# The seven decay levels of an HGRN2 head: one block of matmuls instead of seven spread over the projection

### What does this kernel compute?

```python
f = lb + (1.0 - lb) * jax.nn.sigmoid(chunks(f_logit))
qh = jax.nn.silu(chunks(q)) * (HGRN_HEAD_DIM ** -0.5)
kh = 1.0 - f
vh = chunks(i)
gh = jnp.log(f)
...
    b = jnp.cumsum(gc, axis=-2)
    diff = b[:, :, :, None, :] - b[:, :, None, :, :]
    decay = jnp.exp(jnp.where(causal[None, None, :, :, None], diff, -jnp.inf))
    attn = jnp.einsum('bhtk,bhsk,bhtsk->bhts', qc, kc, decay)
    o = jnp.einsum('bhts,bhsv->bhtv', attn, vc) + jnp.einsum('bhtk,bhkv->bhtv', qc * jnp.exp(b), state)
...
o_h = rmsnorm(o_h, hgrn_norm_g[l]) * jax.nn.silu(og_h.astype(jnp.float32).reshape(B, S, HGRN_HEADS, HGRN_HEAD_DIM))
```

### Which lines change?

Before each scaling, DVE copies the q of the odd blocks and the k of the even blocks, which are the only columns a level's mask keeps, into a tensor of its own for that level; the scalings of q and k become one operation on 128x256. DVE no longer waits for PE inside the levels. PE does all levels, the upper product and the cross product of a head after k-tile 29, in one block. The transposes of q and f move from k-tile 19 to 17, behind the attention values, and the output transpose from k-tile 6 of the next head to 7, ahead of the attention transposes, in another PSUM bank. The masking of all levels by DVE comes after the block.

```diff
@@ -224,16 +224,20 @@
         ks = carve(TB, P)
         vs = carve(TB, DH)
         qkT = carve(2, T)
+        prob_at = at[0]
         prob = carve(2, 3 * P)
         probT = carve(2, 3 * P)
+        lev_x = [work[:, prob_at + n * T:prob_at + (n + 1) * T] for n in range(LEVELS - 1)]
         es = carve(TB, 3 * P)
         qrow = carve(TB, HW)
         orow = carve(TB, HW)
         irow = carve(TB, HW)
         qT = carve(T)
         fT = carve(T)
-        qp = carve(T)
-        kq = carve(T)
+        qk = carve(2, T)
+        qp, kq = qk[:, 0, :], qk[:, 1, :]
+        k0 = carve(T)
+        lev_x.append(carve(T))
         tot = carve(T)
...
+        def level_pair(size):
+
+            n = T // (2 * size)
+            return bass.AP(qk.tensor, qk.offset + size, [qk.ap[0], [2 * size, n], [T - size, 2], [1, size]])
+
         merged = norm_g[:, 0:TB * CH].rearrange("p (b n) -> p b n", b=TB)
...
                 act.wait_ge(ohT_ready, i + 1)
-                nc.scalar.activation(ohT[:, i, :], bank_t[:, 0:T], ACT.Copy).then_inc(ohT_done, 1)
+                nc.scalar.activation(ohT[:, i, :], bank_o[:, T:2 * T], ACT.Copy).then_inc(ohT_done, 1)
...
 
@@ -673,9 +682,9 @@
                 nc.scalar.activation(qT, bank_t[:, 0:T], ACT.Copy, scale=Q_SCALE).then_inc(qT_copied, 1)
                 hi(7)
                 hi(8)
+                act.wait_ge(level_mm, i + 1 + ONE)
+                nc.scalar.activation(crossT, bank_t[:, 0:P], ACT.Copy).then_inc(cross_copied, 1)
                 hi(9)
-                act.wait_ge(level_mm, i * 9 + 9 + ONE)
-                nc.scalar.activation(crossT, bank_t[:, 0:P], ACT.Copy).then_inc(cross_copied, 1)
             for i in range(HEADS):
...
                     pe.wait_ge(staged, i * 5 + 5)
-                    pe.wait_ge(ohT_done, i + ONE)
+                    pe.wait_ge(cross_copied, i + ONE)
...
                     pe.wait_ge(qkT_copied, i + 1)
-                    pe.wait_ge(lev_read, i + ONE)
+                    pe.wait_ge(lev_read, i * TB + ONE)
...
                     pe.wait_ge(prob_ready, i * 4 + 4 + ONE)
-                    pe.wait_ge(oh_ready, i * 2 + ONE)
+                    pe.wait_ge(ohT_done, i + ONE)
...
                         for k in range(3):
@@ -891,27 +900,22 @@
                             last = nc.tensor.transpose(bank_t[:, a * T + b * P:a * T + (b + 1) * P], src[:, b, :], ident)
                     last.then_inc(qfT_ready, 1)
 
-                def h_level(lv):
-                    def go():
-                        if lv == 0:
-                            pe.wait_ge(qT_copied, i + 1)
-                            pe.wait_ge(oa_lo_ready, i + 1)
-                        pe.wait_ge(level_ops, i * 8 + max(lv, 1))
-                        if lv == LEVELS + 1:
-                            nc.tensor.matmul(bank_t[:, 0:P], kq[:, 0:P], qp[:, P:T], start=True, stop=True)\
-                                .then_inc(level_mm, 1)
-                            return
+                def h_levels():
+                    pe.wait_ge(qT_copied, i + 1)
+                    pe.wait_ge(oa_lo_ready, i + 1)
+                    pe.wait_ge(level_ops, (i + 1) * (LEVELS + 2))
+                    for lv in range(LEVELS):
+                        k_lv, q_lv = (k0, qT) if lv == 0 else (lev_x[lv - 1], lev_x[lv - 1])
                         for b in range(TB):
-                            if lv == LEVELS:
-                                last = nc.tensor.matmul(levp[:, lv, b * P:(b + 1) * P], kq[:, b * P:(b + 1) * P],
-                                                        qp[:, b * P:(b + 1) * P], start=True, stop=True)
-                                continue
                             for h in range(2):
                                 t = slice(b * P + h * HB, b * P + (h + 1) * HB)
-                                last = nc.tensor.matmul(levh[h * HB:(h + 1) * HB, lv, b * HB:(b + 1) * HB], kq[:, t],
-                                                        (qT if lv == 0 else qp)[:, t], start=True, stop=True)
-                        last.then_inc(level_mm, 1)
-                    return go
+                                nc.tensor.matmul(levh[h * HB:(h + 1) * HB, lv, b * HB:(b + 1) * HB], k_lv[:, t], q_lv[:, t],
+                                                 start=True, stop=True)
+                    for b in range(TB):
+                        t = slice(b * P, (b + 1) * P)
+                        nc.tensor.matmul(levp[:, LEVELS, t], lev_x[LEVELS - 1][:, t], lev_x[LEVELS - 1][:, t],
+                                         start=True, stop=True)
+                    nc.tensor.matmul(bank_t[:, 0:P], kq[:, 0:P], qp[:, P:T], start=True, stop=True).then_inc(level_mm, 1)
 
...
                     for b in range(TB):
-                        last = nc.tensor.transpose(bank_t[:, b * P:(b + 1) * P], oh[:, b, :], ident)
+                        last = nc.tensor.transpose(bank_o[:, T + b * P:T + (b + 1) * P], oh[:, b, :], ident)
                     last.then_inc(ohT_ready, 1)
 
 
-                return ({7: [a_transpose], 9: [a_scores], 15: [a_probT], KD + 1: [a_values],
-                         KD + 3: [h_transpose], KD + 5: [h_level(0), h_level(1)], KD + 7: [h_level(2)],
-                         KD + 8: [h_level(3)], KD + 9: [h_level(4)], KD + 11: [h_level(5)],
-                         KD + 12: [h_level(6)], KD + 13: [h_level(7)], KD + 15: [h_level(8)]},
-                        {2: [h_values], 6: [h_outT]})
+                return ({7: [a_transpose], 9: [a_scores], 15: [a_probT], KD + 1: [a_values, h_transpose],
+                         KD + 13: [h_levels]},
+                        {2: [h_values], 7: [h_outT]})
 
...
             for i in range(HEADS):
@@ -1264,8 +1266,9 @@
                     .then_inc(oa_lo_ready, 1)
                 dve.wait_ge(qT_copied, i + 1)
                 link(nc.vector.tensor_scalar(fT, bank_t[:, T:2 * T], lbs[:, 1:2], lbs[:, 0:1], ALU.mult, ALU.add))
-                link(nc.vector.scalar_tensor_tensor(qp, bank_t[:, 0:T], Q_SCALE, fT, ALU.mult, ALU.mult))
-                nc.vector.tensor_scalar(kq, fT, -1.0, 1.0, ALU.mult, ALU.add).then_inc(level_ops, 1)
+                nc.vector.scalar_tensor_tensor(qp, bank_t[:, 0:T], Q_SCALE, fT, ALU.mult, ALU.mult)
+                nc.vector.tensor_scalar(k0, fT, -1.0, 1.0, ALU.mult, ALU.add).then_inc(level_ops, 1)
+                link(nc.vector.tensor_scalar(kq, fT, -1.0, 1.0, ALU.mult, ALU.add))
                 lo(6)
                 totals = fT
                 off = 0
@@ -1273,34 +1276,29 @@
                     size = 1 << (lv - 1)
                     blocks = T // size
                     pairs = totals.rearrange("p (n a) -> p n a", a=2)
-                    q_odd = qp.rearrange("p (n a s) -> p n a s", a=2, s=size)[:, :, 1, :]
-                    k_even = kq.rearrange("p (n a s) -> p n a s", a=2, s=size)[:, :, 0, :]
-                    dve.wait_ge(level_mm, i * 9 + (lv + 1) + ONE)
-                    if lv == 1:
-                        dve.wait_ge(level_ops, i * 8 + 1)
-                    link(nc.vector.tensor_tensor(q_odd, q_odd, bc(pairs[:, :, 0:1], [P, blocks // 2, size]), ALU.mult))
+                    active = level_pair(size)
+                    x = lev_x[lv - 1].rearrange("p (n a s) -> p n a s", a=2, s=size)[:, :, ::-1, :]
+                    nc.vector.tensor_copy(x, active).then_inc(level_ops, 1)
                     if lv < LEVELS:
                         nxt = tot[:, off:off + blocks // 2]
-                        link(nc.vector.tensor_tensor(nxt, pairs[:, :, 0], pairs[:, :, 1], ALU.mult))
+                        nc.vector.tensor_tensor(nxt, pairs[:, :, 0], pairs[:, :, 1], ALU.mult)
                         off += blocks // 2
-                    nc.vector.tensor_tensor(k_even, k_even, bc(pairs[:, :, 1:2], [P, blocks // 2, size]), ALU.mult)\
-                        .then_inc(level_ops, 1)
+                    ins = nc.vector.tensor_tensor(active, active, bc(pairs.unsqueeze(3), [P, blocks // 2, 2, size]), ALU.mult)
+                    if lv < LEVELS:
+                        link(ins)
+                    else:
+                        ins.then_inc(level_ops, 1)
                     totals = nxt
                     if lv == 3:
                         lo(7)
-                    dve.wait_ge(level_ops, i * 8 + (lv + 1))
-                    if lv == LEVELS - 1:
-
-                        for b in range(TB):
-                            ins = nc.vector.tensor_tensor(lev[:, :, b * HB:(b + 1) * HB], levh[:, :, b * HB:(b + 1) * HB],
-                                                          lev_mask, ALU.mult)
-                            if b == TB - 1:
-                                ins.then_inc(lev_read, 1)
-                            else:
-                                link(ins)
 
                 lo(8)
-                dve.wait_ge(lev_read, i + 1 + ONE)
+                dve.wait_ge(level_mm, i + 1 + ONE)
+                for b in range(TB):
```

(4 more changed lines are left out.)

### What did one profiled run look like?

The page is one execution under the profiler, slowest core; times in us unless marked ns, Lnnn a source line. Parts: engine busy times, 40 slices in busy tenths (PEclk is TensorE's granted clock), DMA queues, the critical chain, the costliest instruction groups (busy, mean ns, idle before and its releaser), DMA issues.

```text
span 1682.2 us, 22633 instructions
## 1 busy us (share of the span) xinstructions
PE 1311.3 (78%) x9374; PEld 903.5 (54%) x9374; DVE 572.2 (34%) x949; ACT 363.2 (22%) x494; POOL 10.8 (1%) x44
## 2 busy tenths in 40 slices
PE   5999999999999999875674775755755856756754
PEld 4887777777777888652351442532522522523521
DVE  6347666767567565410200100100200201002003
ACT  3343334434443334210010010010100000000100
POOL 0000000000000000000000000000000000000000
PEclk9999999999999999988898897987988987988978
DMA  6555545555545575869999999999999999999995
GB/s 236 186 178 161 161 151 163 163 151 151 168 157 176 182 261 189 324 271 427 426 404 427 426 417 427 424 429 423 428 425 426 416 424 430 412 429 425 426 427 207
DMA packets 150206, 527.24 MB, mean 313 GB/s; under 512 B 11136, under 2 KB 76944, under 8 KB 116496
## 3 DMA queue, kind: packets, MB, share of 16 engines
q1 hardware_dynamic: 145136, 524.09, 79.2%
q10 hardware_dynamic: 5024, 2.49, 0.5%
HBM read 524.46 MB, written 2.10 MB: 313 GB/s over the span
## 4 chain that ended last, share of the span: by engine, by line
PE 61%; DMA 30%; DVE 5%; issue 2%; ACT 1%; SPq 1%; DVEq 0%; ACTq 0%
DMA wslot<-in_w 30%; PE pair L821 12%; PE pair L823 11%; PE pair L822 11%; PE pair L1076 10%; PE four L1052 7%; PE four L1106 3%; PE pair L1094 3%; DVE w_lo L1180 1%; PE four L911 1%; ACT gates L747 1%; DMA norm_g<-in_mix_norm_g 1%; DVE norm_g L1295 1%; SPq L490 0%; PE pair L1018 0%
## 5 line engine op out<-in xcount | busy, mean ns | idle before, releaser
L1076 PE MATMUL pair<-wslot,gates 128*32 128x256 f32 x4096 | 316.1, 476 | 238.8 <-DMA wslot<-in_w 221.2
L1076 PEld LDWEIGHTS pair<-wslot,gates 128*32 128x32 f32 x4096 | 177.5, 136 | 381.7 <-issue 334.7
L821 PE MATMUL pair<-w_hi,act_hi 128*128 128x512 f32 x672 | 274.7, 409 | 1.8 <-DVE w_lo L1180 1.8
L1180 DVE TENSOR_TENSOR w_lo<-wslot,w_hi 128x2048 fp32r<-128x2048 f32 x108 | 246.3, 2287 | 67.9 <-ACT w_hi L574 67.4
L823 PE MATMUL pair<-w_hi,act_lo 128*128 128x512 f32 x672 | 263.3, 392 | 0.0
L822 PE MATMUL pair<-w_lo,act_hi 128*128 128x512 f32 x672 | 262.4, 391 | 0.0
L574 ACT ACTIVATE w_hi<-wslot 128x2048 fp32r<-128x2048 f32 x108 | 206.5, 1913 | 197.8 <-DMA wslot<-in_w_in 103.0
L1479 DVE SCALAR_TENSOR_TENSOR oT<-oT,pair 128x128 f32<-128x128 f32 x32 | 9.2, 288 | 638.4 <-ACT oT L757 638.4
L1094 PE MATMUL pair<-wslot,oT 128*32 128x512 f32 x1024 | 121.9, 603 | 32.9 <-ACT oT L759 18.6
L821 PEld LDWEIGHTS pair<-w_hi,act_hi 128*128 128x128 f32 x672 | 126.4, 188 | 32.5 <-issue 6.9
L823 PEld LDWEIGHTS pair<-w_hi,act_lo 128*128 128x128 f32 x672 | 126.4, 188 | 27.9
(11 more groups left out here) (203 smaller groups left out, 825.9 us busy)
## 6 DMA issues: line engine op xcount, KB each, us to landing
wslot<-in_w SPq DMA_DIRECT2D x192, 2048.0 KB, 19.2
wslot<-in_w_in SPq DMA_DIRECT2D x44, 1024.0 KB, 5.0
wslot<-in_w_in SPq DMA_DIRECT2D x128, 256.0 KB, 3.6
wslot<-in_w_out SPq DMA_DIRECT2D x16, 1024.0 KB, 5.0
wslot<-in_w_br_attn SPq DMA_DIRECT2D x8, 1024.0 KB, 5.0
wslot<-in_w_br_hgrn SPq DMA_DIRECT2D x8, 1024.0 KB, 5.0
resid<-in_x SPq DMA_DIRECT2D x4, 1024.0 KB, 7.6
result<-resid SPq DMA_DIRECT2D x4, 512.0 KB, 2.8
```

The source lines that it names most:

```text
L821: nc.tensor.matmul(dst[:, b, :], xh, wh, start=(k == first), stop=False)
L1076: last = nc.tensor.matmul(hp[c * SL:(c + 1) * SL, 0:2 * P], xg[:, kk, q * SL:(q + 1) * SL], wslot[:, 2 * half:2 * half + 2, k * CH + c * P ...
L1180: nc.vector.tensor_tensor(w_lo[:, u % UNITS], w_raw[:, u % UNITS], w_hi[:, u % UNITS].bitcast(F32), ALU.subtract)\
```

### How fast was the old version?

| | |
|---|---|
| time, median of 3 runs | 1684.62 us (1683.2 to 1684.8) |
| profiled execution, its time and its span | 1684.12 us, 1682.2 us |
| one head, 264.6 to 318.3 us: PE, DVE and ACT busy | 53.46, 36.19 and 22.13 us of 53.70 |
| all heads, 120 to 550 us: PE busy, granted clock, DMA share | 428.00 us of 430.00, 1.00, 0.52 |
| DVE operation on 128x256, two tensors in (L1267) | 425 ns |
| the same with one tensor in, 128x256 (L1268), one call | 0.29 us |
| DVE at work on one unit of weights (L1180) | 2287 ns |

### What did the forecast say?

PE was taken to bound the eight heads, busy 428.0 of 430.0 us, so its savings should come off the end: 1684.6 - 13.2 (breaks) - 2.0 (waits) + 0.5 (small waits) = 1669.9 us, range 1665.5 to 1677.

### What happened to the run time?

The edit saved 1.3% of the run time.

| | before | after |
|---|---|---|
| time, median of 4 runs each | 1684.71 us | 1663.93 us (1662.48 to 1665.34) |
| ratio, 95% interval | | 0.9873 [0.9858, 0.9887] |
| profiled execution, its span | 1682.2 us | 1663.5 us |
| 120 to 550 us: PE busy, granted clock | 428.00 us, 1.00 | 430.00 us, 1.00 |

What follows compares the result with a forecast made beforehand.

Steps and rivals of the forecast that it cites:

- the wait for the low part of the weights: Next head's first unit: PE's 0.25 us wait per head goes as DVE gets there earlier, another 2.0 us saved.
- The size of a 64-column break: Level tasks in the projection: entry and exit cost 0.33 us each; five fewer a head save 13.2 us over eight heads.
- Gathering the 128-column tasks brings next to nothing.: Transposes, upper and cross product: these tasks show hardly any entry and exit cost, so gathering them brings next to nothing.
- DVE's new work and a block that might wait: DVE's levels: about 1.0 us each where 0.9 was busy; level 7 ends about 1 us before PE reaches k-tile 29.
- small waits: An allowance of 0.5 us taken off the gain; the block of levels itself should hardly wait.
- The strongest case on the other side: DVE's copies and scalings take 1.6 us a level, PE stands about 3 us per head before the block: 1693 us.

### Why was the prediction right in kind and 6 us short?

The forecast was 1669.9 us, with a range of 1665.5 to 1677; the kernel went from 1684.71 to 1663.93 us, 1.6 us below the range. A break is a place where small tasks of PE stand between the projection's matmuls; the cost of a task is the distance it puts between the last matmul ahead of it and the second behind it, less two ordinary spacings (0.46 us). Two steps of the forecast failed: the cost of a break was measured only to the second matmul behind it, so that gathering tasks seemed worth next to nothing (2.8 us missed), and the wait for the low part of the weights was sized by the profile's wait (1.9 us missed). The main cause was named rightly: PE sets the pace in the eight heads, and every entry into small matmuls whose weights fill 64 columns of its array and exit from them costs it 0.35 us (the projection's fill 128). Six a head became one, since the matmuls of all seven levels now stand in one block. With the level matmuls alone spread again over seven places of the head, and everything else of the change kept, the kernel took 1681.05 us, so the gathering is worth 17.1 of the 20.8 us (15.7 by the length of a head, 52.79 us against 50.83).

- **The size of a 64-column break.** Forecast 0.33 us beyond the work, so 13.2 us in all. The traces give 0.35: the level matmuls cost 0.81 + 5 x 0.58 = 3.71 us a head, and in the block 2.64 less 0.66 for its six 128-column records (0.11 each), 1.98. That is 1.73 us a head, 13.8 us. This step held. That it is the shape that costs was shown by five more breaks a head of equal work in the changed kernel: 1670.68 us with 128 columns, 1684.66 us with 64. The Trainium skill, in TensorEngine Tiling (Array Packing), Key Properties, says that changing the tiling mode drains TensorE. The traces agree: the first weight load of a 64-column task has 0.35 us of idle time before it that ended in nothing but its own issue (14.1 us in 40), where a 128-column task's load begins along with the matmul before it (both at 302.00 us ahead of the upper product). The attention scores, with weights of 64 rows and up to 256 columns moving, start as late as the levels, 0.32 us after the matmul before them and not 0.23.
- **"Gathering the 128-column tasks brings next to nothing."** This step failed. Each such task indeed costs its work and no more (0.11 us a transpose), but I looked no further than the second matmul behind it. Most of the next handful of matmuls of the projection are 3 to 9 ns further apart than the steady 227 ns: together 0.03 to 0.04 us a break. A head had 15 breaks and has 6, so this is 0.3 us a head, and about half of it stood behind the five level tasks, so the 0.33 us of the first step was short of it too. Why the matmuls are spaced so is not shown. Putting the transposes of q and f right behind the attention values, which end in 64 columns, saves another 0.04 (1.44 us apart, 1.39 together). In all 2.8 us that the sum did not have. With five extra 128-column breaks the head grew by 0.76 us, 0.57 of it in the tasks and 0.19 behind them.
- **The wait for the low part of the weights.** Forecast 0.25 us a head, the wait that the profile lists, and gone because DVE's scalings would no longer wait for PE. That the wait would go held; its size failed. The task ahead of it, the cross product, cost 0.71 us and costs 0.22 without it: 0.49 us, or 0.24 more a head than forecast, 1.9 us over the heads. The profile counts the wait from the end of the cross product's last matmul, but with no wait the next matmul starts 0.24 us before that end. Nor did it take the reason given: in the kernel before with only this low part taken earlier by DVE, ahead of its masks and last scalings, DVE still waited 45.7 us for PE in its scalings and the wait for the low part was gone. The head was 0.24 us shorter there, since PE then waited for DVE at the output transposes; with these moved one k-tile on as well it was 0.53 shorter, and the kernel took 1681.7 us (1685.16 us before, measured beside it).
- **DVE's new work and a block that might wait.** The forecast gave 0.5 us back for small waits, and put DVE's lead at about 1 us. The lead was 3 us: the last scaling ended at 287.6 us, the block began at 290.62, and PE's waits are empty. A level takes about 0.75 us (0.30 for the copy, 0.42 for the scaling, with the total partly under them), not 1.0, because only the scaling is waited for by the next level. The busy time of the three was 0.76 us a level before (42.3 us in 56) and is 0.92 (51.3 us in 56), where the forecast had 0.9 and 1.0. The strongest case on the other side, 1.6 us a level and 1693 us, was far off.

The sum of what was missed: 0.6 + 2.8 + 1.9 + 0.5 = 5.8 us, against 20.6 - 14.7 = 5.9 us, where 20.6 is the gain by the length of a head and 14.7 what the forecast took off.

### What carries over to other kernels?

Where PE is the bottleneck and small matmuls are slipped into a long run of full ones, count the changes of the weights' shape, not only the columns: here one change to 64 columns and back cost as much as one and a half of the 512-column matmuls around it. Let the other engine keep a copy of each step's operands if that allows all matmuls of the odd shape to stand together, as long as it is ahead by then. Measure the cost of a break over a whole period and not to the second matmul behind it, size a wait by the starts of the matmuls around it and not by the idle time listed, and when a wait is taken away, look for the next place where the same two engines meet.

### What did the runs show that I had not expected?

- After every break seen, of whatever shape, the projection needs some matmuls to return to its spacing of 227 ns; over seven heads with five extra 128-column breaks this came to 0.04 us a break.
- A wait of 0.25 us by the profile cost PE 0.49 us. PE and its weight loads (PEld) in the kernel before, at the start of the next head (start us, length us, idle before), and then in the kernel before with the low part of the weights taken earlier, where nothing is waited for:

```profile
305.43 0.38 PE L901 MATMUL four<-wslot 128*128 128x128 f32 x2
306.02 0.19 PEld L821 LDWEIGHTS pair<-w_hi,act_hi 128*128 128x128 f32 x1 [0.40 <-issue]
306.05 0.47 PE L821 MATMUL pair<-w_hi,act_hi 128*128 128x512 f32 x1 [0.24 <-DVE w_lo L1180]
306.13 0.19 PEld L822 LDWEIGHTS pair<-w_lo,act_hi 128*128 128x128 f32 x1
306.36 0.39 PE L822 MATMUL pair<-w_lo,act_hi 128*128 128x512 f32 x1
306.36 0.19 PEld L823 LDWEIGHTS pair<-w_hi,act_lo 128*128 128x128 f32 x1
306.59 0.39 PE L823 MATMUL pair<-w_hi,act_lo 128*128 128x512 f32 x1
```

```profile
305.50 0.38 PE L901 MATMUL four<-wslot 128*128 128x128 f32 x2
305.61 0.19 PEld L821 LDWEIGHTS pair<-w_hi,act_hi 128*128 128x128 f32 x1
305.64 0.48 PE L821 MATMUL pair<-w_hi,act_hi 128*128 128x512 f32 x1
```

  From the start of the cross product (L901) to that of the next matmul it is 0.62 us with the wait and 0.14 without, 0.48 us. The profile counts PE's idle time from the end of the cross product, 305.43 + 0.38 = 305.81 us, and so lists 0.24; without the wait the next matmul overlaps the cross product by 0.24 us. The Trainium skill says in TensorE: Matmul & The Clock Gate, Step-by-step: what each phase is for, that TensorE pulls weight loads ahead of matmuls under way, so that the next weights load meanwhile; the ordinary rows agree (the load of L823 begins at the start of L822, 0.23 us ahead of its own matmul). Behind the short cross product the load leads its matmul by only 0.03 us, with the wait and without it, so a lost lead of the load is not what makes the wait dearer.
